# Two-layer hybrid backbone step on 8 cores: the order of pooling sums, modulation strips and rope rows, and attention items taken two at a time

## The edit

It has six parts.

1. Features come in the order `zp1`, `zp0`, then `QC 3`, then `u1`, `u0`. The part of VectorE that follows GpSimd's sums (`left`) moves from `h0` to `h1`.
2. The modulation waits for all four pieces of a half strip and then issues the four matmuls. In layer 1, `W3` moves behind the modulation and behind the first group's norm, and the stretch of items that holds the modulation is 26 items (20 to 46) instead of 22.
3. Rope rows of all four layer-0 groups are loaded at the start, ahead of `w_in`, two of them in the buffers of the other parity; K1[2]'s go into `R3`. Four semaphores instead of two. SyncE waits for the last block of `w_in` before it loads strip 4.
4. Attention items go in pairs with three buffers `pt`. ScalarE does the two exponentials and then the units that ended in both items.
5. The halo units of a sample group move to the head of the attention before its own projections.
6. Row statistics of K1[0] move from `Y` to the head of S0[3]'s attention; those of P1 move to its end, and P1's norm into the stage behind it, between the `AT` and the output tiles.

```diff
-NPT = 2
+NPT = 3
@@ key_phase
-        u += [("Y", after)] + ([("KX", t)] if whole else []) + [("KV", t, 0), ("KV", t, 1)] + ([("KT", groups[i - 1])] if i else [])
-        u += [("S", x) for x in early[i:i + 1]] + norm_units(after)[1:] + [("RM", t), ("KC", t)]
-        u += [("RL", x) for x in list(groups)[i + 1:i + 2] if i]
+        u += [("Y", after)] if after else []
+        u += ([("KX", t)] if whole else []) + [("KV", t, 0), ("KV", t, 1)] + ([("KT", groups[i - 1])] if i else [])
+        u += [("S", x) for x in early[i:i + 1]] + (norm_units(after)[1:] if after else []) + [("RM", t), ("KC", t)]
+def halo_units(t):
+    return [("XH", t), ("H", t)]
@@ proj_units
-    u += [("QC", t, 2), ("f", t, "u1"), ("QC", t, 3), ("f", t, "zp1"), ("QT", t, 2)]
-    u += [("f", t, "u0"), ("QT", t, 3)] + [("f", t, x) for x in ("zp0", "h0", "c0", "h1", "c1")] + [("PO", t, 1)]
+    u += [("QC", t, 2), ("f", t, "zp1"), ("f", t, "zp0"), ("QC", t, 3), ("QT", t, 2), ("f", t, "u1"), ("QT", t, 3)]
+    u += [("f", t, x) for x in ("u0", "h0", "c0", "h1", "c1")] + [("PO", t, 1)]
+def turned_after(t, j):
+    nkt = len(attention_items(t)) // 4
+    return (j + 1) * nkt + (3 if nkt > 2 else 1)
@@ PROGRAM
-    (S0[3], [("W1",), ("AT", S0[2], 3)] + mixed_units(out_units(S0[2]), mod_units(1, range(6))) + [("RL", K1[0]), ("RL", K1[1]), ("by", 20)]
-     + mod_units(1, range(6))[5:] + [("W3", 1), ("by", 42)]
-     + norm_units(K1[0]) + [("S", K1[1]), ("CK", 1)] + key_phase(K1[0:3], P1, (K1[2], P1))),
-    (None, [("AT", S0[3], 3)] + out_units(S0[3]) + [("W2",), ("KT", K1[2]), ...
+    (S0[3], [("W1",), ("S", K1[0]), ("AT", S0[2], 3)] + mixed_units(out_units(S0[2]), mod_units(1, range(6))) + [("by", 20), ("RL", K1[0]), ("RL", K1[1]), ("RL", K1[2])]
+     + mod_units(1, range(6))[5:] + [("by", 46)]
+     + norm_units(K1[0]) + [("W3", 1), ("S", K1[1]), ("CK", 1)] + key_phase(K1[0:3], None, (K1[2],)) + [("S", P1)]),
+    (None, [("Y", P1), ("AT", S0[3], 3), ("N", P1, 0), ("N", P1, 1)] + out_units(S0[3]) + [("N", P1, 2), ("N", P1, 3)]
+     + [("W2",), ("KT", K1[2]), ...
@@ modulation, TensorE
                 for g in range(4):
+                    e.wait_ge(*at("d_wp%d" % (4 * kk + g), l, n))
+                for g in range(4):
                     k = 4 * kk + g
-                    e.wait_ge(*at("d_wp%d" % k, l, n))
@@ attention, TensorE (each first score matmul also waits for act_exp of item idx - 2)
-                scores(0)
-                for idx in range(n):
-                    if idx:
-                        values(idx - 1)
-                    if idx + 1 < n:
-                        scores(idx + 1)
+                for p in range(0, n, 2):
+                    scores(p)
+                    scores(p + 1)
+                    if p:
+                        values(p - 2)
+                        values(p - 1)
+                    for idx in (p, p + 1):
+                        for _ in range(counts[idx]):
+                            next(feed)
                     for j in range(3):
-                        if idx == min((j + 1) * nkt + 3, n - 1) if nkt > 2 else idx == (j + 1) * nkt + 1:
+                        if p + 1 == turned_after(a, j):
                             for _ in attended(a, j):
                                 pass
+                values(n - 2)
                 values(n - 1)
@@ attention, ScalarE
+                    if idx % 2 and idx > 1:
+                        wait(("pv", a, idx - 3))
                     e.activation(out=pt[:, idx % NPT, :], ..., func=AF.Exp, scale=0.125)
-                    if idx:
-                        for u in ends[idx - 1]:
+                    if idx % 2:
+                        for u in ends[idx - 1] + ends[idx]:
                             unit(u)
@@ start, GpSimd
+            for t in K0:
+                rope_load(t)
+            gains_in(0)
             weights_in(0, ("K", KO, ZAO))
-            rope_load(K0[0])
-            rope_load(K0[1])
-            gains_in(0)
@@ SyncE
-            wait(("d_wiZ", 0))
+            wait(("d_wiF", 0))
             pieces_in(0, 4)
```

More of the change, by code:

```diff
@@ L80, in norm_units, with key_phase @@
     return [("Y", t)] + [("N", t, kp) for kp in range(4)] + ([("XE", t)] if t[0] == "K" else [])
-def key_phase(groups, behind, early=(), whole=False):
+def key_phase(groups, behind=None, early=(), whole=False):
     u = []
@@ L593, in feature @@
             def feature(t, name):
-                if name == "u1" and t[0] == "P":
+                if name == "zp1" and t[0] == "P":
                     e.wait_ge(*at("d_wiF", t[1]))
@@ L795, in early_stats @@
             def early_stats(t):
-                if t[1] == 1:
+                if t == K1[0]:
+                    wait(*r2_free(("MA", 1, 0, 0)))
+                elif t[1] == 1:
                     wait(("dve_yb", K1[0], 3))
-                stats(t, [late[:, 5000:6024] if t[1] else pt[:, i % 2, :] for i in range(4)])
-            def late_stats(t):
-                if t == K1[0]:
-                    wait(*r1_free("Y", t))
-                    stats(t, [ybf[:, i, :] for i in range(4)])
+                stats(t, [R2[:, 2048:3072] if t == K1[0] else late[:, 5000:6024] if t[1] else pt[:, i % 2, :] for i in range(4)])
             def normed(t, kp):
@@ L902, in unit @@
                 kind = u[0]
[L903 to L905 removed]
+                if kind == "S":
                     early_stats(u[1])
@@ L1294, in attention @@
                             gated(j)
-                        if idx == (j + 1) * nkt + (3 if nkt > 2 else 1):
-                            attended(a, j)
                     for u in ends[idx]:
                         unit(u)
+                    for j in range(3):
+                        if idx == turned_after(a, j):
+                            attended(a, j)
                 gated(3)
@@ L1486, in unit @@
                 kind = u[0]
-                if kind == "S" or u == ("Y", K1[0]):
+                if kind == "S":
                     norm_rows(u[1])
```

59 lines of the change are left out of this document (28 added, 31 removed).

## The computation

```python
def _layer(x, mod, ...):
    shift, scl, gate = jnp.split(mod, 3, axis=-1)        # mod = silu(c) @ w_ada[l] + b_ada[l]
    xn = _rmsnorm(x, norm_g) * (1 + scl) + shift
    q, k, v, z_a, h_c, b_c, c_c, z_c, u_p, z_p = jnp.split(xn @ w_in, SPLIT_IDX, axis=-1)
    q = _rmsnorm(q, q_g); k = _rmsnorm(k, k_g)           # per head
    k_all = concat(_apply_rope(k), ctx_k)                # samples; prompts have neither
    attn = _attend(q, k_all, v_all) * silu(z_a)
    conv = b_c * _short_conv(c_c * h_c, conv_w, conv_b) * silu(z_c)
    pool = _pool_mix(u_p, pool_w, pool_scale) * silu(z_p)   # windows 2, 4, 8, 16
    return x + gate * (concat(attn, conv, pool) @ w_out), k, v
```

## Where the time went without the edit

| | us |
|---|---|
| median of 3 runs | 1274.49 (1273.33 to 1274.9) |
| the profiled execution | 1267.1 |
| span of its slowest core (core 4) | 1265.5 |
| its eight cores | 1258.3 to 1265.5 |
| TensorE busy | 940.8 (74% of the span) |
| ScalarE busy | 637.2 (50%) |
| VectorE busy | 519.0 (41%) |
| GpSimd busy | 354.5 (28%) |

### Profiler output for the unedited kernel

How to read it: one execution, slowest core, us unless ns; L and a number is a source line. 1 busy time by engine, 2 the same in 40 slices (tenths; PEclk the granted TensorE clock), 3 DMA queues, 4 the chain that set the end, 5 groups by cost and what they waited for, 6 DMA issues and landing times.

```text
span 1265.5 us, 20895 instructions; the slowest of 8 cores (1258.3 to 1265.5 us)
## 1 busy us (share of the span) xinstructions
PE 940.8 (74%) x7891; PEld 491.9 (39%) x7996; DVE 519.0 (41%) x955; ACT 637.2 (50%) x800; POOL 354.5 (28%) x405
## 2 busy tenths in 40 slices
PE   4662877698868886798688865677877797688775
PEld 1252533244434443454343323454343344344332
DVE  0253773553444344424441101434766634352213
ACT  0263331146756775677474425681342177467881
POOL 1152421512330333033312201225504343403104
PEclk9776988798988998999899976788988898899897
DMA  9997002823000000000006792200500002000101
GB/s 230 269 242 158 26 1 70 65 67 109 1 1 1 10 2 1 1 6 6 1 1 189 176 213 31 84 10 15 103 1 1 1 5 89 1 1 18 51 1 67
DMA packets 41059, 73.49 MB, mean 58 GB/s; under 512 B 8896, under 2 KB 17344, under 8 KB 40960
## 3 DMA queue, kind: packets, MB, share of 16 engines
q1 hardware_dynamic: 27360, 52.07, 13.6%
q0 software_dynamic: 13600, 20.09, 10.9%
HBM read 78.85 MB, written 9.45 MB: 70 GB/s over the span
## 4 chain that ended last, share of the span: by engine, by line
PE 49%; DVE 12%; DMA 11%; ACT 10%; issue 10%; POOL 7%; DVEq 1%; SPq 0%; POOLq 0%; ACTq 0%
PE pp L638 9%; PE pp L601 8%; PE pp L706 8%; PE pp L733 7%; ACT pt L936 6%; DMA R<-w_ada 4%; PE pp L553 4%; PE pp L574 3%; PE pp L469 3%; DMA mixf<-rows 2%; DMA wo<-w_ada 2%; PE pp L489 2%; DVE R L990 2%; PE pp L530 2%; POOL R L1420 1%
## 5 line engine op out<-in xcount | busy, mean ns | idle before, releaser
L936 ACT ACTIVATE pt<-pp 128x1024 bf16<-128x1024 f32 x448 | 453.1, 1023 | 281.9 <-PE pp L706 258.7
L601 PE MATMUL pp<-xn,wi 128*128 128x512 bf16 x732 | 195.9, 400 | 49.8 <-DVE R L1147 33.8
L733 PEld LDWEIGHTS pp<-V,pt 128*128 128x128 bf16 x2368 | 115.1, 101 | 88.9 <-issue 24.3
L733 PE MATMUL pp<-V,pt 128*128 128x65 bf16 x2368 | 127.5, 198 | 15.9 <-DVE R L1284 8.8
L1458 POOL TENSOR_TENSOR xb<-R,xb 128x512 f32<-128x512 f32 x56 | 71.0, 1269 | 196.0 <-DVE R L1214 196.0
L601 PEld LDWEIGHTS pp<-xn,wi 128*128 128x128 bf16 x768 | 67.5, 101 | 140.8 <-issue 35.0
L706 PE MATMUL pp<-qg,KT 64*128 64x512 bf16 x576 | 117.4, 407 | 0.1
L1214 DVE TENSOR_TENSOR R<-pp,gbc 128x512 f32<-128x512 f32 x64 | 44.0, 690 | 129.0 <-PE pp L638 127.4
L489 PE MATMUL pp<-identb,R 128*128 128x128 bf16 x480 | 48.1, 273 | 47.7 <-DVE R L990 33.6
L1451 POOL TENSOR_TENSOR mixf<-R 128x512 bf16<-128x512 f32 (+1 forms) x16 | 18.5, 1155 | 226.9 <-DVE R L1177 215.0
L638 PE MATMUL pp<-wo,mix 128*128 128x512 bf16 x235 | 70.3, 400 | 13.9 <-DVE mix L1205 11.7
(11 more groups left out here) (161 smaller groups left out, 1225.6 us busy)
## 6 DMA issues: line engine op xcount, KB each, us to landing
wo<-w_ada SPq DMA_DIRECT2D x48, 256.0 KB, 7.6
xb<-xs SPq DMA_DIRECT2D x4, 2048.0 KB, 19.5
wi<-w_in POOLq DMA_DIRECT2D x2, 3072.0 KB, 65.7
qg<-w_ada SPq DMA_DIRECT2D x24, 256.0 KB, 8.9
R<-w_ada SPq DMA_DIRECT2D x24, 256.0 KB, 9.5
wi<-w_in POOLq DMA_DIRECT2D x4, 1024.0 KB, 32.0
ys<-xb SPq DMA_DIRECT2D x8, 512.0 KB, 2.7
mixf<-rows POOLq DMA_DIRECT2D x14, 256.0 KB, 8.7
```

Source lines behind the costliest of these rows:

```text
L601: mm = first(e.matmul(banks[b], lhsT=wi[:, k, FEATS[name]:FEATS[name] + 128], rhs=xn[:, k, :], start=(k == 0), stop=(k == 7)))
L733: mm = e.matmul(banks[4 + ab][:, 66 * i:66 * i + 65], lhsT=pt[:, idx % NPT, ab * 512 + i * 128:ab * 512 + (i + 1) * 128], rhs=V[:, vt, ab, ...
L936: e.activation(out=pt[:, idx % NPT, :], in_=pp[:, st * 512:(st + 2) * 512], func=AF.Exp, scale=0.125)._wait_ge(*at("st", a, idx)).then_inc ...
```

## Forecast, written ahead of the run

A sample attention was taken as a TensorE stage with holes, the layer-1 key phase as a chain through four engines. Terms 43 + 14 + 20 + 22 + 13 = 112 us off the median 1274.5 gave 1162.5, range 1132 to 1192.

## Timing with the edit

The kernel now needs 7.1% less time.

The changed kernel took 1183.14 us in the median of 4 runs (1182.01 to 1187.95). The kernel before took 1273.95 us on the same chip. The ratio is 0.9294 (95% interval 0.9267 to 0.932), so 90.8 us were gained. The forecast was 1162.5 with a range from 1132 to 1192: the time lies inside the range, 21 us above the forecast. The profiled execution took 1183.21 us, its slowest core, core 6, 1181.6.

The account below looks back on a forecast made before the run.

Parts of the forecast that it names:

- pairs without gain: Rival: in attention, ScalarE's later units take all that pairs give; 20 us less gained, 1182.5 us; chance 0.1.
- strips at their old pace with the statistics only moving their wait: Rival: modulation keeps 13.7 us a strip; terms 4 and 5 give 12 and 5, 1180.5 us; chance 0.12.
- three signs of being wrong: TensorE waits for `pt` or ScalarE at most pairs' heads; strips come no closer than 13 us; `PO 1` waits.
- Order of the features (43): Term 1: GpSimd rotates the last query tile before the pooled sums, removing TensorE's waits; 43 us, between 34 and 48.
- The rival in which the sums are late at `PO 1`: Pooled sums come late where next needed and the wait moves; term 1 falls to about 10, 1195.5 us; chance 0.07.
- Rope rows (14): Term 2: rope rows loaded at the start remove GpSimd's 15.82 us wait, costing 2 us there; 14 us, between 12 and 16.
- Pairs (20): Term 3: attention items in twos save 0.15 us a pair, plus 4 of cover, less 10; 20 us, between 8 and 36.
- the charge of 10: Deduction in term 3: ScalarE is late in some pairs, 2 us an attention, 10 us in all.
- Modulation (22): Term 4: layer 1's last strips take 11 us each, ending at 745 instead of 770 us; 22 us, between 12 and 28.
- key phase (13): Term 5: layer-1 key phase loses waits, four items and P1's norm, with payback behind the attention; 13 us, between 5 and 22.
- the 6 us of the forecast: In term 5: moving statistics and square root earlier takes 6 us off the 9.9 us wait for K1[0]'s scaled rows.
- Halo (0): Halo's 48 small matmuls move to where TensorE waits for the last attention's result; nothing gained, between -4 and +2 us.

Follow-up runs that it names:

- n_left: Changed kernel with only VectorE's products with the second pooled sum moved back from `h1` to `h0`: 1173.80 us, 0.9252 of the kernel before.
- u_rope: Changed kernel with K0[0]'s and K0[1]'s rope rows behind the keys' block of `w_in`, the other two loaded in the key phase: 1191.65 us, 0.9317.
- r_behind: Changed kernel with all four rope-row loads and the gains behind the keys' block of `w_in` on GpSimd's queue: 1185.92 us, 0.9273.
- u_s0: Changed kernel with K1[0]'s row statistics taken just before its norm again: 1192.01 us, 0.9358 of the kernel before.
- u_w3: Changed kernel with layer 1's three late `w_in` blocks queued right behind the modulation, ahead of K1[0]'s norm: 1218.06 us, 0.9538.
- u_p1: Changed kernel with P1's statistics and norm back in the last part of S0[3]'s attention: 1181.32 us, 0.9277.
- u_feat: Changed kernel with the old order of features and the second pooled sum behind `h0` again: 1215.28 us, 0.9581.
- u_single: Changed kernel with attention items one at a time and two buffers of probabilities: 1209.09 us, 0.9546 of the kernel before.

## Afterwards

### Why the prediction was right, and where it missed

The time lies in the wide range, but outside the forecast's own range of 1143 to 1179, and it lies where two rivals put it that were not the cause: pairs without gain (1182.5) and strips at their old pace with the statistics only moving their wait (1180.5). Of the three signs of being wrong two came: `PO 1` waits (14.3 us), and strips 0 to 4 come 13.0 to 13.8 us apart. The third did not: the scores wait for ScalarE only in the last attention.

**Order of the features (43).** The mechanism and both sizes held: 31.0 us in the attentions and 9.0 outside by the table, 41.5 timed. (The parts that the forecast names, 32, 4 and 9, add up to 45.) What the diff moved beside it I costed at nothing: `left` from `h0` to `h1`. The rival in which the sums are late at `PO 1` named the place and was argued away with "8.6 us of features before 7 us of sums". That counts GpSimd's sums and not VectorE's queue behind them, where `c0`'s 3 us now stand. It cost 14.3 us of waits, and undoing it gains 10.2, so the term is 31. This step failed, and it is about half of the 21 us missing.

**Rope rows (14).** The wait of 15.8 us is gone. The stage before P0 is 6 to 9 us shorter, or 12.9 with the sum back at `h0` (n_left). Undoing the rows shows 5 to 8. Two sizes were off. The wait that comes back in u_rope is 10.4 us, not 15.8: the other 5.4 most likely went with strip 4's later place in SyncE's order, which the forecast priced at nothing. And the extra rows at the start cost more than the forecast's 2 us: on the eight cores the first keys' projection starts at 68.7 to 72.5 us in the two of the kernel after (medians 70.8 and 69.8), at 64.1 to 67.2 in u_rope and at 64.1 to 66.4 before (medians 66.0 and 66.1). That is 4 to 5 us for the rows and their place in front (with all four loads behind the keys' block, in r_behind, the median is 68.2), and nothing for what else changed at the start. 10.4 less 4 to 5 is about the 5 to 8 that u_rope shows.

**Pairs (20).** 25.1 us. A pair saved 0.18 us by the timeline and 0.22 by the working time of four attentions, for 0.15. The waits for VectorE fell there by 4.5 us in all, for 4 forecast, though the wait that the forecast meant fell by more and others rose. Those for ScalarE rose by 4.0, where 8 of the charge of 10 were meant for these four. The 4.1 us of waits for the halo, which pairs also brought, were not forecast. S0[3]'s attention gained nothing that can be told from its spread. The Trainium skill ("TensorE: Matmul & The Clock Gate", Part 3: Packing small matmuls) has weights overlap matmuls in flight only when the row group differs. Here the second pair's matmuls follow the first's after 0.225 us on the same row groups, which is 512 columns at 2.4 GHz (0.213) and 0.01, so nothing of a weight load shows; the trace speaks against the rule for such pairs.

**Modulation (22) and key phase (13).** S0[3]'s attention became 48.5 us shorter and the stage behind grew by 10.9, together 37.6 gained for 35 forecast. The pace of a strip was not 11 us but 13.0 to 13.8 between the first loads of strips 0 to 4, as the rival had it. The end came in time all the same: behind the first load of strip 3 only one such step, 7.4 us and 5.2 us to the last half follow, not three steps of 11. From that load to the end of the transposes it is 37.7 us, where the forecast had 37 from other parts, so the size of this term is in part luck; the transposes end 80.2 us after the attention's start, where the forecast had 82.5. Nearly all of this hangs on W3's place (29 to 34 us). The statistics gave the 6 us of the forecast (u_s0). Two expected gains of the key phase did not come. The waits of TensorE in S0[3]'s attention, kernel after:

```profile
PE pp L501 <- ACT xn L829: 7.6, 2, 6.7
PE pp L629 <- DMA xb<-ck: 7.0, 1, 7.0
```

The wait for the cached keys was to go "because they no longer stand behind `W3`" and went from 3.8 to 7.0 us. Their load goes out at 708.08 us, behind the norm and ahead of the blocks (716.05), 13 us before TensorE has it; in u_w3, with the blocks long issued, the wait is 11.4. And a wait of 6.7 us on ScalarE's half of the norm is left, where one of 5.2 was to vanish. P1's norm is worth nothing where it was moved (u_p1).

**Halo (0).** 7 us, above the high end of 2. That the work is "moved to where TensorE waits for the last attention's result" was the right mechanism, and then its work in the old place, in the full part of the attention, was to be counted as gained.

**The sum.** By stages, the forecast's gain beside that of the table, in us: the start 14 and 6; the stage before S0[0] 4.5 and -2; the four attentions that turn queries 52 and 47; S0[3] with the stage behind it 35 and 38; P1 and the stage before S1[0] 4.5 and -3; the rest 2 and -1. The loss is outside attention. There the sum behind `h1` takes 3 to 4.4 us four times, the waits for four pieces 3.6 and the rope rows' own transfer 4. In the attentions the parts are not a sum. The four take 519.9 us before and 473.2 in the kernel after, a gain of 47. With the old order of features but pairs (u_feat) they take 512.9, a gain of 7; with the new order but single items (u_single) 501.7, a gain of 18. So each is worth far more beside the other (order 40, pairs 29) than alone, and the forecast, which added them, had no term for that. Both variants keep the halo's new place, and u_feat also the old place of the second sum. Which waits bring the effect about was not worked out; TensorE idles for 88 us in these attentions before, for 97.5 in u_feat, 63.4 in u_single and 67.0 in the kernel after.

### What to carry to other kernels

Of an edit that reorders one engine's work, list what the same diff does to each other engine's queue, and cost even the move of one call by two features: here such a move, unpriced, took back a quarter of the largest gain. Put work with no urgent user into the part of a stage where the bounding engine waits already. A part that is worth little alone can be worth much beside another, so try the undone part in the finished kernel, too. And when two queues load at the same time, order them by first use: three blocks of weights 46 us too early held back the strips that everything waited for, by 30 us.

### What the runs showed of the hardware that I had not expected

Rope rows of 256 KB, put on GpSimd's queue at 95.3 us behind three blocks of weights, were waited for until 120.9 us in the kernel before and until 115.4 in u_rope. In the former SyncE's queue had taken 2 MB more at 92.85 us, ahead of them; in the latter it took them at 113.81. So the time that a transfer takes behind a backlog may depend on what another queue holds, too. These two kernels differ in more than that; u_w3 shows the same with one edit, for strips on SyncE's queue beside blocks on GpSimd's.

Two pairs of half-height matmuls start 0.225 us apart, and the full-array values 0.53 us after the first of the two, so about 0.08 us more than the pairs themselves; a single pair is followed after 0.32 us, about 0.1 more than its 0.21. In this kernel it is the change to the full array that costs, not the pair, and taking items in twos halves the changes.
